# The last head of a linear-attention layer without its two blocks of filler matmuls

### What does this kernel compute?

```python
def hgrn2(q_pre, f_pre, v, lb):
    q = jax.nn.silu(q_pre)
    f = lb + (1.0 - lb) * jax.nn.sigmoid(f_pre)
    k = (1.0 - lb) * jax.nn.sigmoid(-f_pre)
    ...
    def step(state, inp):
        qc, kc, vc, gc = inp
        b = jnp.cumsum(gc, axis=2)
        diff = b[:, :, :, None, :] - b[:, :, None, :, :]
        w = jnp.exp(jnp.where(causal[:, :, None], diff, -jnp.inf))
        attn = jnp.einsum('bhtd,bhsd,bhtsd->bhts', qc, kc, w)
        ...

def rg_lru(xc, w_r, b_r, w_i, b_i, lam):
    r = jax.nn.sigmoid(jnp.einsum('bsnc,ncd->bsnd', xh, w_r) + b_r)
    ig = jax.nn.sigmoid(jnp.einsum('bsnc,ncd->bsnd', xh, w_i) + b_i)
    log_a = -LRU_C * r * jax.nn.softplus(-lam)
    a = jnp.exp(log_a)
    u = jnp.sqrt(-jnp.expm1(2.0 * log_a)) * (ig * xf)
    _, hs = lax.associative_scan(combine, (a, u), axis=1)
```

### Which lines change?

The two blocks of filler matmuls in the last head (`hd == HG_H - 1`, and the last LRU block `b == HG_H - 1`) are taken out. The wait on `l_evac` ahead of the first block stays where it is; the one ahead of the second goes with it, but the same wait stands again ahead of the LRU matmuls. All else is as it was.

```diff
@@ -3195,7 +3195,6 @@
                 if hd < HG_H:
                     if s == 2 and hd == HG_H - 1:
                         pe.wait_ge(l_evac, 2 * hd)
-                        stay_busy(pe, proj.acc[1][1], ones, 17)
                     if s <= 5:
                         level(hd, s)
                     if s == 1:
@@ -3237,9 +3236,6 @@
                             for f in range(2):
                                 tail.turn_p(pe, f, score_banks[f])
                 for b in plan.lru_mul.get(i, []):
-                    if b == HG_H - 1:
-                        pe.wait_ge(l_evac, 2 * b)
-                        stay_busy(pe, proj.acc[1][1], ones, 21)
                     pe.wait_ge(w_lru_in, 32)
                     pe.wait_ge(proj.finished, proj.finish_no[plan.index[("x", b)]])
                     pe.wait_ge(l_evac, 2 * b)
```

### Where does the old version spend its time?

The page is one execution under the profiler, slowest core; times in us unless marked ns, Lnnn a source line. Parts: engine busy times, 40 slices in busy tenths (PEclk is TensorE's granted clock), DMA queues, the critical chain, the costliest instruction groups (busy, mean ns, idle before and its releaser), DMA issues. The chain is left out here.

```text
span 3783.9 us, 50326 instructions
## 1 busy us (share of the span) xinstructions
PE 3600.0 (95%) x20110; PEld 2997.2 (79%) x20110; DVE 1972.0 (52%) x3065; ACT 1504.6 (40%) x2513; POOL 474.9 (13%) x366
## 2 busy tenths in 40 slices
PE   6899999999888789999999999999999999999997
PEld 3688888777667678888888788887888888888886
DVE  7455555466557634755455553436533444454543
ACT  3322222255545443565565642324322444442332
POOL 1000000044211000011010160120000000025021
PEclk7999999999998899999999999999999999999999
DMA  9643333322543346422223163335734657553332
GB/s 349 245 156 111 123 102 96 103 75 79 175 121 90 87 127 198 128 82 88 85 76 92 54 200 97 95 89 104 128 117 118 120 103 108 110 130 101 93 96 88
DMA packets 579929, 448.40 MB, mean 119 GB/s; under 512 B 64390, under 2 KB 500050, under 8 KB 578416
## 3 DMA queue, kind: packets, MB, share of 16 engines
q1 hardware_dynamic: 571504, 421.18, 40.7%
q10 hardware_dynamic: 6048, 19.14, 1.3%
q0 software_dynamic: 2144, 4.87, 0.4%
HBM read 387.61 MB, written 57.46 MB: 118 GB/s over the span
## 5 line engine op out<-in xcount | busy, mean ns | idle before, releaser
L2086 DVE TENSOR_TENSOR w_lo<-w,w_hi 128x512 fp32r<-128x512 f32 x428 | 290.4, 698 | 501.3 <-ACT w_hi L2079 501.0
L2079 ACT ACTIVATE w_hi<-w 128x512 fp32r<-128x512 f32 x428 | 259.8, 625 | 478.5 <-PE od_acc L2065 146.6
L4190 DVE TENSOR_TENSOR w_lo<-w,w_hi 128x512 fp32r<-128x512 f32 x260 | 232.8, 901 | 352.8 <-ACT w_hi L4092 351.4
L4061 PE MATMUL ta_acc<-u_hi,w_hi 128*128 128x512 f32 x960 | 375.2, 391 | 2.7 <-POOL u_lo L3998 1.4
L4063 PE MATMUL ta_acc<-u_hi,w_lo 128*128 128x512 f32 x960 | 373.7, 389 | 0.0
L4062 PE MATMUL ta_acc<-u_lo,w_hi 128*128 128x512 f32 x960 | 373.6, 389 | 0.0
L4092 ACT ACTIVATE w_hi<-w 128x512 fp32r<-128x512 f32 x260 | 163.5, 630 | 440.5 <-PE ta_acc L4063 435.2
L2063 PE MATMUL od_acc<-u_hi,w_hi 128*128 128x512 f32 x768 | 304.4, 396 | 1.8 <-DVE u_lo L2758 1.8
L2065 PE MATMUL od_acc<-u_hi,w_lo 128*128 128x512 f32 x768 | 299.3, 390 | 0.0
L2064 PE MATMUL od_acc<-u_lo,w_hi 128*128 128x512 f32 x768 | 299.0, 389 | 0.0
L2063 PE MATMUL ev_acc<-u_hi,w_hi 128*128 128x512 f32 x608 | 251.7, 414 | 12.6 <-DVE w_lo L2086 4.1
(11 more groups left out here) (727 smaller groups left out, 8113.0 us busy)
## 6 DMA issues: line engine op xcount, KB each, us to landing
w<-in_o_w_in_dram SPq DMA_DIRECT2D x260, 256.0 KB, 8.0
p_w<-in_w_in_dram SPq DMA_DIRECT2D x72, 512.0 KB, 5.7
w<-in_e_w_in_dram SPq DMA_DIRECT2D x144, 256.0 KB, 3.0
mod_w<-in_w_ada_dram SPq DMA_DIRECT2D x32, 1024.0 KB, 11.7
w<-in_ple_gate_w_dram SPq DMA_DIRECT2D x128, 256.0 KB, 2.7
gate_w<-in_w_ada_dram SPq DMA_DIRECT2D x16, 1024.0 KB, 6.1
z_w<-in_w_in_dram SPq DMA_DIRECT2D x64, 256.0 KB, 2.9
w<-in_e_w_out_dram SPq DMA_DIRECT2D x64, 256.0 KB, 2.7
```

Source lines behind the costliest of these rows:

```text
L2079: act.activation(self.w_hi[m % self.ring][:], self.w[m % self.ring][:], ACT.Copy).then_inc(self.hi_set, 1)
L2086: eng.tensor_tensor(self.w_lo[m % self.ring][:], self.w[m % self.ring][:], self.w_hi[m % self.ring][:].bitcast(F32), ALU.subtract).then_in ...
L4061: pe.matmul(bank, hi, hi_x[:, k, :], start=(k == 0), stop=False)
L4190: dve.tensor_tensor(self.w_lo[m % RING][:], self.w[m % RING][:], self.w_hi[m % RING][:].bitcast(F32), ALU.subtract).then_inc(self.lo_set, 1)
```

### What were the times without the change?

| | us |
|---|---|
| time, median of 3 runs | 3785.07 (3784.65 to 3785.84) |
| the profiled execution's own time | 3785.66 |
| span of its trace | 3783.9 |
| TensorE matmuls busy | 3600.0 (95%) |
| VectorE busy | 1972.0 (52%) |
| ScalarE busy | 1504.6 (40%) |
| GpSimd busy | 474.9 (13%) |
| mean granted TensorE clock | 0.978 of full speed |

### What happened to the run time?

Run time stayed within half a per cent, up by 0.12%.

| | before | after |
|---|---|---|
| time, median of 21 runs each, us | 3786.74 | 3790.67 |
| ratio to before, 95% interval | | 1.0012 (1.0006 to 1.0017) |
| the profiled execution's own time, us | 3785.66 | 3793.16 |
| span of its trace, us | 3783.9 | 3790.3 |
| TensorE matmuls busy, us | 3600.0 | 3597.2 |

The change makes the kernel slower by 0.12%, 0.0012 x 3786.74 = 4.5 us (2.3 to 6.4 us); the two medians differ by 3.9 us. TensorE lost 38 filler matmuls, and the kernel gained nothing for it.

The account below looks back on a forecast made before the run. TensorE was taken as nearly always busy around the change, but waiting anyway at both fillers. Direct gain 0 us, dips of 1 and 2.5 us: 3785.1 + 1 + 2.5 = 3788.6 us, between 3784.5 and 3792.

Parts of the forecast that it names:

- The removed 8.81 us of TensorE work lie off the path: Fillers of 3.96 and 4.85 us, in waits for VectorE's copy and ScalarE's lx, become idle time; direct gain 0 us.
- A dip behind each gap: TensorE's granted clock falls behind idle stretches of about 5.2 and 6.1 us; one such dip loses 1.7 us.
- The first costs 1 us: Dip at the score matmuls: at most 1.7 us, of which 1.26 us can vanish in TensorE's wait at 2154.14 us.
- The second costs 2.5 us: Dip at the last LRU matmuls: no slack in TensorE and a longer idle stretch, so up to two dips' worth.

### Why was the prediction right, and where it was not?

**The time.** 3788.6 us was forecast (+3.5 us), between 3784.5 and 3792, most likely within 0.2%. It came to 3790.67 us, +4.5 us (2.3 to 6.4), within 0.2% and inside the range. The kernel before was itself 1.7 us slower in the longer measurement (3786.74 for 3785.07 us).

**Main cause.** The slowdown is TensorE's clock. Without its filler the second gap (the wait ahead of the last LRU matmuls) is an idle stretch of 5.75 us; the granted clock falls to half in it, and the LRU matmuls (2.04 us in place of 1.10) and the first projection matmuls behind it run at half rate. That costs 2.0 us there and, by the delay, 1.3 us more at the start of the odd layer. With the second block alone taken out the same two losses appeared (2.2 and 1.3 us; ratio 1.0009, 0.9999 to 1.0018); with the first alone taken out there was none (ratio 0.9996, 0.9986 to 1.0005). These ratios alone do not tell the two runs apart; the distances between matmuls in their traces do.

**"The removed 8.81 us of TensorE work lie off the path": right.** The score matmuls behind the first gap still waited for VectorE (5.16 us now in place of 3.96 us of filler and 1.25 us of waiting), and the LRU matmuls still started 0.10 us after ScalarE had written lx.

**"A dip behind each gap": right.** The granted clock was 0.66 from 2148 to 2152 us and 0.50 from 2172 to 2176 us, where the kernel before had 1.00. With the fillers cut to half, idle stretches of 3.26 and 3.77 us still brought both dips, and the kernel was no faster for it (ratio 1.0013, 1.0003 to 1.0022).

**"The first costs 1 us": mis-sized, it cost 0.0 us.** The mechanism was the one foreseen: slack in the 1.26 us wait of the next score matmuls. From the scores of slot 2 to those of slot 3 it was 5.88 us before, 4.62 us of it without the wait; it is 5.84 us now, with no wait. So the dip cost TensorE 5.84 - 4.62 = 1.2 us, and the wait gave all of it back. The forecast had charged up to 1.7 us and left 1 us over where the subtraction gives 0.4. With this block alone out, the value matmuls of slot 3 came 13.19 us behind the last projection matmul ahead of the gap, exactly as before.

**"The second costs 2.5 us": nearly right, it cost 2.0 us** from the value matmuls of slot 3 to the score matmuls of slot 6 (2.0, 2.2 and 2.1 us in the three traces that have it without its filler and with nothing added). In the changed kernel's trace the LRU matmuls happened to come 0.2 us earlier behind those value matmuls (14.65 us for 14.89), and from them to the scores of slot 6 it was 7.58 us in place of 5.32, 2.3 us more. The windows of the changed kernel give 4 x (0.28 + 0.50 + 0.07) = 3.4 us of full-speed time withheld from 2168 to 2180 us; that is 6.8 us at half clock, and 2.2 us of them fell before TensorE was back at 2171.99 us. The Trainium skill, "TensorE: Matmul & The Clock Gate", section "Terms", puts the penalty at the throttled time times (1 - K/N), half of it here; by that rule, at 6.8 us of half clock, the estimate would be 3.4 us. The trace agrees only once the idle part is taken off: half of 6.8 - 2.2 = 4.6 us is 2.3 us, as measured behind the gap.

**What the prediction left out: the third dip, 1.3 us.** It let the delay run through to the end and did not ask what the delay does to later idle stretches. At the odd layer's start TensorE waits 1.52 and 1.81 us in both kernels, 400 us behind the change. In the kernel before the clock held through them; 2 us later it does not, and from the first to the twelfth step of its projection it is 8.95 us instead of 7.62. That the delay does it, and not the dip before it, was shown by two runs: the kernel before with 1.8 us of extra matmuls behind the LRU matmuls had no dip in the even layer but this one (8.96 us), and the changed kernel with 6 extra matmuls, 3.4 us late in all, did not have it (7.64 us), each in one trace. Why a delay matters is not shown: that the clock can change only at times of its own, and the wait then falls otherwise between them, would fit. The terms are thus 0 + 2.0 + 1.3 = 3.3 us where 1 + 2.5 = 3.5 us were forecast: the sum was right in part because two errors cancelled. The remainder of 1.2 us to the measured 4.5 us is within its interval, and no run assigns it.

### What carries over to other kernels?

Filler matmuls in a wait that TensorE has anyway cost nothing, and what they are worth is read behind the wait: the work that would run at half clock, less the slack of the next wait. The first block here was worth 0 us, since 1.26 us of slack stood behind it, and the second 3.3 us, since none did; half a block was worth next to nothing (0.1 us of the 3.3). In a kernel bound by TensorE a delay can bring a clock dip at a later borderline wait or take it away (1.3 us here: 2 us of delay brought it, 3.4 us did not), so differences of that size are judged by the granted clock of the later stages before they are put down to the change.

### What did the runs show of the hardware?

That the clock's dips keep their place in the program from one execution to the next was not expected. Among eight traces, every one where TensorE reached the odd layer's start 1.7 to 2.2 us late had the dip there (five), and the three that reached it on time or 3.4 us late did not. The Trainium skill, "TensorE: Matmul & The Clock Gate", section "What's actually happening", calls the monitor's window free-running and the number of slow matmuls variable from run to run. In the three traces here that have the second gap without filler and with nothing added, its dip cost 2.0 to 2.2 us, so little of that variation is seen.

It was also not expected that fillers in the first 1.95 us of a stretch of 5.2 us would not help: the clock fell in 3.26 us of idleness as it did in 5.18 us. Nor does the fall follow the start of the idleness at one distance. Read in windows of 0.2 us, it came in the changed kernel 4.7 us (first gap) and 3.5 us (second gap) after TensorE had fallen idle; with the fillers cut to half it came 2.9 and 4.7 us after, the last of these 0.9 us after TensorE had gone back to work. And short waits add up: 1.52 and 1.81 us with 1.1 us of matmuls between them were enough for a dip in five traces, and in the other three they were not.
